# Value rows summed one per slot in TensorE's order, and the samples' dots spread over two heads

### Which function is being tuned?

```python
def block(xb):                       # 128 tokens
    q = (xb @ w_q).reshape(blk, PEER_HEADS, 2, half)
    ...                              # normalise q, scores against keys, top 16 of the sums of pairs
    idx = e1 * PEER_NKEYS + e2       # (tokens, 8 heads, 16)
    gate = jax.nn.softmax(sc, axis=-1)
    h = jax.nn.gelu(jnp.einsum('thkd,td->thk', u_tab[idx], xb))
    w = gate * h
    return jnp.einsum('thk,thkd->td', w, v_tab[idx])
```

### Which lines change?

Two things. First, the sum of the value rows stood in the order in blocks of four (`sums`), at every fourth slot, seven slots after the first row's place in the count; each row's sum (`value_sum`) now stands by itself, four slots after its own place, so that the first three rows of a former block come three, two and one slots earlier and the fourth where it was. The first head's sums stay together in fours. Second, the eight samples' dots, with their gathers and the `row` jobs that go with them, stood at every second slot of head 26; they now stand at every fourth slot of heads 25 and 26. The closing work of tile 2 (`REST_AT`) begins at slot 6 of head 27 instead of slot 1, and the four samples' sums of each half stand one after the other in one slot.

```diff
--- before.py
+++ after.py
@@ -47,8 +47,14 @@
 LAST_PAIR = ITERS // 2 - 1
 PARTS, PT, PC = 4, 32, 256
 SAMPLE_ROUTES_AT = 19
-SAMPLE_DOTS_AT, SAMPLE_SUMS_AT = 26, 28
-REST_AT = {0: 18, 1: 20, 2: 27, NT: 30}
+SAMPLE_DOTS_AT, SAMPLE_SUMS_AT, SAMPLE_STEP = 25, 28, 4
+REST_AT = {0: (18, 1), 1: (20, 1), 2: (27, 6), NT: (30, 1)}
+
+
+def sample_at(n, k):
+
+    b, odd = divmod(TOPK * (n - SAMPLE_DOTS_AT) + k, SAMPLE_STEP)
+    return b if odd == 0 and b in range(S) else None
 
 
 def group(j):
@@ -272,23 +278,23 @@
     for at, events in takes.items():
         behind[at] = events + behind.get(at, [])
     for j, at in REST_AT.items():
-        behind.setdefault((at, 1), []).append(("order", j))
+        behind.setdefault(at, []).append(("order", j))
         for k, e in enumerate(rest(j)):
-            behind.setdefault((at, k + 2), []).append(e)
+            behind.setdefault(divmod(TOPK * at[0] + at[1] + 1 + k, TOPK), []).append(e)
             if e[2] == "pe":
-                behind.setdefault((at, k + 4), []).append(("take", e))
+                behind.setdefault(divmod(TOPK * at[0] + at[1] + 3 + k, TOPK), []).append(("take", e))
     taken = [[("late rows",)]] + [[("take", e)] for e in wo[1]] + [[e] for e in x1[1]]
     for k, events in zip((0, 1, 3, 4, 6, 8, 10), taken):
         behind[-1, k] = events + behind.get((-1, k), [])
     choices = choices_at()
     for n in range(-1, ITERS + 2):
         for k in range(TOPK if n <= ITERS else LAG):
-            if n == SAMPLE_DOTS_AT and k % 2 == 0:
-                out.append(("sample dot", k // 2))
+            if sample_at(n, k) is not None:
+                out.append(("sample dot", sample_at(n, k)))
             if n == SAMPLE_SUMS_AT and k == 0:
                 out.append(("sample weights",))
-            if n == SAMPLE_SUMS_AT and k in (6, 7, 14, 15):
-                out.append(("job", 1, "ssum", k % 2, k // 8))
+            if n == SAMPLE_SUMS_AT and k in (LAG, LAG + 8):
+                out += [("job", 1, "ssum", i, k // 8) for i in range(2)]
             if n == SAMPLE_SUMS_AT + 1 and k in (5, 7):
                 out.append(("x2", NT, k // 2 - 2))
             if n + 1 < ITERS:
@@ -305,18 +311,20 @@
                 out.append(("weights", n))
                 if n % 2:
                     out.append(("spread", n // 2))
-            d = FIRST_SUMS.get((n, k), TOPK * (n - 1) + k - 3 - LAG)
-            if d % 4 == 0 and d in range(LAST_PAIR * PAIR) and (d >= TOPK or (n, k) in FIRST_SUMS):
-                out.append(("sums", *divmod(d, TOPK)))
-                if d + 4 == LAST_PAIR * PAIR:
+            if (n, k) in FIRST_SUMS:
+                out += [("sum", 0, FIRST_SUMS[n, k] + i) for i in range(4)]
+            d = TOPK * (n - 1) + k - LAG
+            if d in range(TOPK, LAST_PAIR * PAIR):
+                out.append(("sum", *divmod(d, TOPK)))
+                if d + 1 == LAST_PAIR * PAIR:
                     out += [("base",), ("embed",)]
+            d = TOPK * (n - 1) + k - 3 - LAG
             if d % 4 == 0 and d in range(LAST_PAIR * PAIR, ITERS * TOPK):
                 out += [e for i in range(4) for e in closing(*divmod(d % PAIR + i, PAIR // PARTS))]
             if (n, k) == (END - 1, 12):
                 out += [("masks",), ("compact",)]
-            b = (TOPK * (n - SAMPLE_DOTS_AT) + k + 1) // 2
-            if k % 2 and b in range(S):
-                out += [("job", 1, "row", b, s) for s in range(2)]
+            if sample_at(n, k + 1) is not None:
+                out += [("job", 1, "row", sample_at(n, k + 1), s) for s in range(2)]
             out += choices.get((n, k), [])
             out += behind.get((n, k), [])
     return out + finish_part(PARTS - 1)
@@ -375,13 +383,13 @@
 
 def u_number(n, k):
 
-    before = k // 2 + 1 if n == SAMPLE_DOTS_AT + 1 else S if n > SAMPLE_DOTS_AT else 0
-    return n * TOPK + k + before
+    behind = (n - SAMPLE_DOTS_AT - 1) * TOPK + k
+    return n * TOPK + k + (min(behind // SAMPLE_STEP + 1, S) if behind >= 0 else 0)
 
 
 def u_sample(b):
 
-    return U_SAMPLE + 3 * b
+    return U_SAMPLE + (SAMPLE_STEP + 1) * b
 
 
 def v_number(n, k):
@@ -782,8 +790,9 @@
                 for k in range(TOPK if n <= ITERS else LAG):
                     if n < 0 and k % (TOPK // 2) == 0:
                         pool.wait_ge(first_ok, k // (TOPK // 2) + 1)
-                    if n == SAMPLE_DOTS_AT and k % 2 == 0:
-                        gather_u(u_sample(k // 2), idxT[:, FIRST + k // 2:FIRST + k // 2 + 1])
+                    b = sample_at(n, k)
+                    if b is not None:
+                        gather_u(u_sample(b), idxT[:, FIRST + b:FIRST + b + 1])
                     if n + 1 < ITERS:
                         gather_u(u_number(n + 1, k), idx[:, (n + 1) % AHEAD, k:k + 1])
                     at_v = FIRST_V.get((n, k), TOPK * (n - 1) + k - LAG)
@@ -1766,11 +1775,11 @@
                         last = mm(out[b], qT[:, i, b], keysT[:, 2 * (4 * h + a) + i, :], start=True, stop=True)
                 last.then_inc(s_done, 1)
 
-            def sums(n, k):
-
-                d = n * TOPK + k
-                j, first, final = n // PH, d % SLOTS == 0, (d + 4) % SLOTS == 0 or d + 4 == LAST_PAIR * PAIR
-                if first:
+            def value_sum(n, k):
+
+                d, m = n * TOPK + k, v_number(n, k)
+                j, left = n // PH, min((n // PH + 1) * SLOTS, LAST_PAIR * PAIR) - d
+                if d % SLOTS == 0:
                     if j:
                         pe.wait_ge(y_read, j)
                     pe.wait_ge(ap_ok, 1)
@@ -1778,17 +1787,16 @@
                         mm(Y[:, s, :], aP, x1[:, j, 512 * s:512 * s + 512], start=True, stop=False)
                 if d % PAIR == 0:
                     pe.wait_ge(wpv_ok, d // PAIR + 1)
-                for i in range(4):
-                    slot, before, _ = V_PLACE[v_number(n, k) + i]
-                    pe.wait_ge(v_in[slot], 16 * (before + 1))
-                    g = tokens_of(d // PAIR, (d + i) % PAIR)
-                    c = g // 8
-                    for s in range(2):
-                        last = mm(Y[32 * c:32 * c + 32, s, :], wpadV[d // PAIR % 2][:, g, :],
-                                  vbuf[slot][:, 512 * s:512 * s + 512], start=False, stop=final)
-                    last.then_inc(v_used, 1)
-                if final:
-                    pe.wait_ge(v_used, v_number(n, k + 3) + 1)
+                slot, before, _ = V_PLACE[m]
+                pe.wait_ge(v_in[slot], 16 * (before + 1))
+                g = tokens_of(d // PAIR, d % PAIR)
+                c = g // 8
+                for s in range(2):
+                    last = mm(Y[32 * c:32 * c + 32, s, :], wpadV[d // PAIR % 2][:, g, :],
+                              vbuf[slot][:, 512 * s:512 * s + 512], start=False, stop=left <= 4)
+                last.then_inc(v_used, 1)
+                if left == 1:
+                    pe.wait_ge(v_used, m + 1)
                     pe.sem_inc(y_done, 1)
 
             def base(c):
@@ -1846,8 +1854,8 @@
                     pe.wait_ge(masks_ok, 1)
                     pe.wait_ge(pst_ok, args[0] + 1)
                     mm(R[:, 0:6 * PARTS], same_row, part_stats, start=True, stop=True).then_inc(mixed, 1)
-                elif what == "sums":
-                    sums(*args)
+                elif what == "sum":
+                    value_sum(*args)
 
 
 # ---- launch: one core; the host only lays data out ----
```

### Where does the old version spend its time?

One profiled execution on the slowest core, in us unless ns is written; L12 is line 12 of the kernel. 1 busy time (PEld: TensorE's weight loads), 2 busy tenths in 40 slices (PEclk: granted clock), 3 DMA queues, 4 the chain that ended last, 5 costly groups with the idle time before them and its releaser, 6 DMA issues.

```text
span 2010.8 us, 20968 instructions
## 1 busy us (share of the span) xinstructions
PE 1587.2 (79%) x7320; PEld 942.5 (47%) x7320; DVE 1173.7 (58%) x3036; ACT 425.3 (21%) x861; POOL 1002.4 (50%) x1067
## 2 busy tenths in 40 slices
PE   9999998899879789899987996663654657476666
PEld 7888887755645456566634551131311112221123
DVE  1110238677677566765686666676877667666422
ACT  2310211214432221421111131121211110211012
POOL 0000005454556446554665666656666666567653
PEclk9999999998988889899987998886887887698888
DMA  7336528899999999999998999989999999989985
GB/s 287 119 140 233 186 79 321 327 411 357 357 404 408 392 354 401 392 399 367 367 396 303 405 387 411 408 327 367 347 361 354 380 354 365 347 324 384 359 316 177
DMA packets 173190, 672.22 MB, mean 334 GB/s; under 512 B 20727, under 2 KB 24439, under 8 KB 159262
## 3 DMA queue, kind: packets, MB, share of 16 engines
q0 software_dynamic: 151520, 546.94, 71.5%
q1 hardware_dynamic: 21494, 123.88, 16.1%
q10 hardware_dynamic: 72, 0.07, 0.0%
HBM read 663.40 MB, written 7.41 MB: 334 GB/s over the span
## 4 chain that ended last, share of the span: by engine, by line
PE 52%; DVE 22%; issue 13%; DMA 5%; another core or an unknown queue 4%; POOL 3%; ACT 1%; DVEq 0%; PEld 0%; SPq 0%; PEldq 0%; POOLq 0%; ACTq 0%
PE PJ L1739 17%; PE PJ L1612 10%; DVE at L1470 9%; PE PJ L1596 7%; PE Y L1787 7%; DMA at<-in_u_tab,idx 2%; PE PJ L1623 2%; DMA at<-in_v_tab,idxV 2%; POOL at L767 1%; POOL at L758 1%; DVE at L1340 1%; PE Y L1825 1%; PE PJ L1635 1%; DVE inds L1339 1%
## 5 line engine op out<-in xcount | busy, mean ns | idle before, releaser
L758 POOL DMA_INDIRECT at<-in_u_tab,idx x512 | 486.9, 951 | 594.4 <-DVEq L1358 299.4
L1470 DVE CUSTOM_DVE_ANT_0 at<-at,XD 128x1024 f32<-128x1024 f32 x512 | 611.2, 1215 | 133.2 <-DMA at<-in_u_tab,idx 93.5
L767 POOL DMA_INDIRECT at<-in_v_tab,idxV x512 | 489.5, 956 | 383.3 <-PE Y L1787 179.1
L1787 PE MATMUL Y<-at,at 128*32 128x512 f32 x1920 | 461.5, 677 | 113.7 <-DMA at<-in_v_tab,idxV 65.2
L1739 PE MATMUL PJ<-at,at 128*128 128x264 f32 (+2 forms) x1920 | 419.6, 377 | 18.7 <-issue 14.7
L1739 PEld LDWEIGHTS PJ<-at,at 128*128 128x128 f32 x1920 | 348.3, 194 | 94.8 <-issue 39.3
L1787 PEld LDWEIGHTS Y<-at,at 128*32 128x32 f32 x1920 | 100.6, 119 | 414.9 <-issue 263.2
L1612 PE MATMUL PJ<-at,at 128*128 128x256 f32 (+2 forms) x960 | 230.7, 396 | 13.6 <-issue 10.7
L1612 PEld LDWEIGHTS PJ<-at,at 128*128 128x128 f32 (+2 forms) x960 | 170.4, 181 | 74.0 <-issue 31.4
L1596 PE MATMUL PJ<-at,at 128*128 128x256 f32 (+1 forms) x640 | 150.3, 392 | 7.9 <-issue 7.9
L1596 PEld LDWEIGHTS PJ<-at,at 128*128 128x128 f32 (+1 forms) x640 | 110.8, 176 | 48.0 <-issue 21.0
(11 more groups left out here) (278 smaller groups left out, 1440.3 us busy)
## 6 DMA issues: line engine op xcount, KB each, us to landing
at<-in_w_blk SPq DMA_DIRECT2D x72, 1024.0 KB
at<-in_w_q SPq DMA_DIRECT2D x16, 1024.0 KB, 7.9
at<-in_w_o SPq DMA_DIRECT2D x8, 1024.0 KB, 6.8
at<-in_u_tab,idx POOLq DMA_INDIRECT x512
at<-in_v_tab,idxV POOLq DMA_INDIRECT x512
at<-in_state SPq DMA_DIRECT2D x4, 1024.0 KB
out_st_s<-at SPq DMA_DIRECT2D x4, 1024.0 KB
at<-in_w_pg SPq DMA_DIRECT2D x2, 2048.0 KB
```

Of the source, the lines that this page charges most:

```text
L758: pool.indirect_dma_start(ubuf[slot], None, u_tab, bass.IndirectOffsetOnAxis(rows_of, 0)).then_inc(u_in[slot], 16)
L767: pool.indirect_dma_start(vbuf[slot], None, v_tab, bass.IndirectOffsetOnAxis(rows_of, 0)).then_inc(v_in[slot], 16)
L1470: v.tensor_tensor_reduce(out=t, in0=t, in1=XD[:, :], scale=1.0, scalar=0.0, op0=ALU.mult, op1=ALU.add, accum_out=hraw[:, n % 2, k:k + 1]). ...
L1787: last = mm(Y[32 * c:32 * c + 32, s, :], wpadV[d // PAIR % 2][:, g, :], vbuf[slot][:, 512 * s:512 * s + 512], start=False, stop=final)
```

### What were the times without the change?

| | before |
|---|---|
| time, median of 3 runs | 2023.55 us (2002.83 to 2032.8) |
| time of the profiled execution | 2012.69 us, span 2010.8 us |
| PE busy | 1587.2 us (79%), granted clock 0.895 of full |
| PEld (weight loads) | 942.5 us (47%) |
| DVE busy | 1173.7 us (58%) |
| POOL busy | 1002.4 us (50%), 1,067 instructions |
| DMA | 672.22 MB, mean 334 GB/s |
| of it the gathers (software queue) | 546.94 MB, 71.5% of the DMA engines' time |
| of it the weight streams (hardware queue) | 123.88 MB, 16.1% |

### What was predicted before the run?

The prediction took the gathers to set the pace, partly starved by GpSimd's waits. From 2023.5 us it took 28 for earlier buffer release and nothing for the samples' dots: about 1996 us, 8 times in 10 between 1950 and 2035.

### Did it help?

Change in run time: +5.0%.

The changed kernel took 2120.66 us (median of 10 runs, 2106.87 to 2126.36) against 2022.67 us before: a ratio of 1.0505, 95% interval 1.0463 to 1.0547. It is slower by 5%. The profiled execution has a span of 2110.3 us, 99.5 more than before.

The account below looks back on a forecast made before the run.

Parts of the forecast that it names:

- 28 for value buffers that come free earlier: Loop of heads: three of four value buffers free one to three slots earlier; a fifth of a 142 us ceiling, 28 us.
- The change removes no work: Whole change: it only frees value buffers earlier and takes no work away; no time of its own was given.
- The pace is set by the gathers: Loop of heads: DMA engines have packets nearly all the time, yet move 383 and 358 GB/s against 410 at best.
- Most of those waits should go: GpSimd's 52 waits for value buffers, 179.4 us: release about 4.5 us earlier exceeds the mean wait of 3.5 us.
- part of the gain would turn into waits for dots: GpSimd in the loop: part of the freed time becomes waits for dots, 140.2 us before; no size given.
- The samples' dots: Samples' dots spread over two heads: moves VectorE work of a few us, counted as nothing.
- The way to the other side: TensorE stops at every slot for its own value tile, delaying work behind; 2055 us more credible; slower by over 2%: 0.11.
- its worst case, 2080 us: TensorE's waits for value tiles, 60.9 us in 55 waits, double and GpSimd's side gives nothing back: about 2080 us.

### Why was the prediction wrong?

The prediction was 1996 us, 8 times in 10 between 1950 and 2035: 2023.5 less 28 for value buffers that come free earlier. The measured time is 2120.66 us.

**The main cause.** The change took the concurrency from the value sums. Four consecutive rows write four different 32-partition groups of the accumulator, and TensorE ran their 16 matmuls in 1.94 us; a row by itself between other jobs took 1.90 us for its 4. The sums' busy time rose from 461.5 to 699.6 us with the same matmuls. Two runs show it from both sides. With the old order and waits, but rows of one group put together in a block, the sums' busy time rose to 746.1 us and the kernel was slower by 6.1% (2133.91 against 2011.62 us). With the new order and waits, but half the columns left out of each sum, the sums' busy time was 476.9 us and the slowdown fell from 5.05% to 1.9% (2048.59 against 2011.62 us). "TensorEngine Tiling (Array Packing)" of the Trainium skill, section "Key Properties", says that tiles of the array operate independently and that different ones can run their matmuls in parallel. This case's trace agrees, with 16 matmuls in 1.94 us.

**Why it reached the end.** TensorE was near its limit where the change acts most: busy for 710 of the 800 us from 400 to 1200 us. After, it was busy for 751.5 of 800 and did 2,996 matmuls instead of 3,310. The jobs behind the sums came late and VectorE waited for them: its waits for TensorE's results grew from 56.4 to 201.6 us (350 to 1950 us), and its dots came late with them. In the run that only put rows of one group into a block, these waits were 200.1 us. From 400 to 1200 us 428 gathers were issued instead of 471, and the DMA engines moved 351 GB/s instead of 381.

**The step that failed** is "The change removes no work", read as if it added none either. The prediction's sum has no term for TensorE's own time, because the cost of a row's sum was taken as independent of its neighbours; that term was 238.1 us of TensorE's busy time. The trace of before held the answer in its timeline, where a block's 16 matmuls of 512 columns took 1.94 us; the rule that deals the rows over the groups stood in the code.

**"The pace is set by the gathers"** was only half of it. Beside a DMA share of 0.98, TensorE was at 89% in the same stretch. After the change the DMA share is 0.93 there: gathers had waited for an engine, and now wait more.

**"Most of those waits should go"** was right in direction. GpSimd's wait for value buffers fell from 179.4 to 100.0 us, but its wait for the dots rose from 140.2 to 315.8. The prediction had said that part of the gain would turn into waits for dots; the wait for the dots grew by more than the other one fell. Even with half the columns left out, which brought the sums' busy time back near that of before, the two waits were 63.1 and 272.9 us, together 336.0 against 319.6 before. The two streams of gathers are issued in turn by one engine, so the reading is that an earlier free buffer in one stream gains nothing while the other stream is late. The forecast gain of 28 us is thus seen in no run.

**The samples' dots**, counted as nothing, were next to nothing: that part alone had a ratio of 1.0033 (0.9995 to 1.007).

**The way to the other side** that the prediction named, TensorE stopping at every slot for its own tile, is the smaller part: those waits put alone into the old kernel made it slower by 1.3% (2037.61 against 2011.62 us, interval 0.9 to 1.6%). The prediction gave 0.11 to a slowdown of over 2%, and named this as the strongest reason; even its worst case, 2080 us, is short of the measured time. Its detail was off, too. The waits for value tiles in the late stretch did not double; they fell from 60.9 to 42.0 us. New was a wait for the weights of a pair of heads, 51.4 us in 5 times there, because the pair's first sum stands one slot behind the event that makes the weights instead of four. With those waits alone in the old kernel, TensorE waited for the weights as well, 37.7 us from 350 to 1950 us.

**The split** is an estimate. Of 5.05 points, lost concurrency has 3.1 by the run with half the columns, and 3.8 by the run with the waits alone (5.05 less 1.26), which leaves 1.3 to 1.9 for the earlier waits. But both runs change other things a little: half the columns also cheapen rows that ran alone before, the waits alone also bunch the sums, and both ran at a lower granted clock (0.833 and 0.822 over the span, against 0.919 in the changed kernel). The run with one group in a block points higher: there 284.6 us more of busy sums went with 122.3 us more of time, 0.43 us for each, and at that rate the 238.1 us of the change give 102 us, all of the 98.0 that it lost. So lost concurrency has about three fifths of the slowdown or more, and the rest is open between the waits for tiles, the wait for the weights and the clock.

### What carries over to other kernels?

Before matmuls are moved apart, read how many of them a stretch of the timeline holds: 16 in the time of 4 says that their neighbours pay for each other, and that their order is part of their cost. A matmul's mean duration does not show this (677 ns before, 643 after); the busy time of the group does. And a high DMA share isn't proof of a DMA bound: look at which engine is near full in the same window (here 0.98 beside a TensorE that was busy for 89%).

### What did the hardware show that was not expected?

Four groups of 32 columns together cost 1.94 us against 4 x 1.90 for four rows that each run alone, a factor of 3.9. Against rows of one group back to back (14 matmuls in 6.17 us, so about 7.05 us for 16, an estimate) it is 3.6. "TensorE: Matmul & The Clock Gate" of the Trainium skill, section "Measured speedup vs the span model", gives a speedup of 2.38 for three column tiles and has no row for four column tiles. By either factor this trace has more per tile (0.9 or 0.98 against 0.79). The overlap is not only among the sums: a projection whose weights are 8 columns wide took part. In the changed kernel single matmuls of a sum and of this projection run in turn:

```profile
727.98 0.62 PE L1795 MATMUL Y<-at,at 128*32 128x512 f32 x1
728.19 0.59 PE L1605 MATMUL PJ<-at,at 128*8 128x256 f32 x2
728.44 0.59 PE L1795 MATMUL Y<-at,at 128*32 128x512 f32 x1
728.62 0.38 PE L1605 MATMUL PJ<-at,at 128*8 128x256 f32 x1
```

The two sums start 0.46 us apart, about as in a row alone (4 matmuls in 1.90 us, the last of them 0.59), and two matmuls of the projection start between them, which take about 0.45 us when 16 of them run by themselves in 3.62 us.

The granted clock, a mean over stretches at its two levels of 2.4 and 1.2 GHz, did not follow the kernel's time: it was 0.895 over the span before, 0.919 in the slower changed kernel, whose TensorE was busy for longer, and 0.822 in the run with only the waits added to the old order, whose sums came bunched, in 332.3 us. That run's clock in 40 slices fell in the second half, where TensorE was busy for less and stood in waits (TensorE's busy tenths first, then the clock):

```profile
PE   9999998899888799998948973555523337554457
...
PEclk9999999899888898998978995686766555677678
```

From 1240 to 1260 us it was 0.50 there, the lower level, and from 1320 to 1340 us 1.00, the upper one. How much of that run's 1.3% is the clock and how much the waits was not tried.
